# Three up projections of a two-block transformer, with the weights made the stationary operand and high and low tokens multiplied together

## The chip, the cores and the metric

One core of a Trainium2 chip. The metric is device microseconds of one execution, median of several runs.

## What is computed

256 tokens of width 1024, all in float32, pass through two blocks one after the other. The first block has two layers, a pooling layer (a) and a stick-breaking attention layer (b), and each ends in a gated feed-forward part of hidden width 2816. The second block has one layer, which ends in a feed-forward part of hidden width 4096 with a squared relu:

```python
def rmsnorm(x, g):                       # float32, mean over the 1024 columns
    return x * rsqrt(mean(x * x) + 1e-6) * g
def swiglu(h, w_gu, w_down):
    gate, up = jnp.split(h @ w_gu, 2, axis=-1)
    return (jax.nn.silu(gate) * up) @ w_down
# layers a and b:
x = x + swiglu(rmsnorm(x, norm_ffn), w_gu, w_down)       # w_gu (1024, 5632), w_down (2816, 1024)
# last layer:
h = rmsnorm_2(x, norm_mlp)
x = x + jnp.square(jax.nn.relu(h @ w_mlp_in)) @ w_mlp_out    # (1024, 4096), (4096, 1024)
```

Everything else (pooling, memory attention, stick-breaking attention, the two sparse attentions) is not touched by the change.

## The kernel before, in words

**Products in three passes.** Every large product is made from rounded parts. An operand is split into a high part (rounded to `fp32r`) and a low part (the rest), and high x high, high x low and low x high are summed in PSUM (`PASSES`, line 314). Weights come in units of 128 x 2048 (1 MB), numbered through the whole program (`U0`). Unit u goes through a ring of four slots: SyncE loads it (`load`, L337) once unit u-4 has been multiplied (semaphore `s_mm`), ScalarE writes the high part (`split_hi`, L463), VectorE the low part, in place over the loaded data (`split_lo`, L942), and TensorE waits for `s_lo` of that unit. One chunk is 128 rows of the contraction; a unit of an up projection holds 4 chunks x 512 columns, so two units make a block of 512 columns.

**Tokens.** `x_sb` holds x with tokens on partitions. `x_flips` (L1679) transposes it on TensorE into banks 4 to 7; `transposed_hi` and `transposed_lo` scale it by gamma and write `a_hi` and `a_lo` (8 chunks x 256 tokens). The reciprocal rms of a token (`inverse_rms`, L956) is not multiplied in here but later.

**Gated projections** (`gated_pe` L1904, `gated_act` L638, `gated_dve` L1118; 11 blocks in each of layers a and b). A block is 256 gate columns and the 256 up columns that belong to them. Tokens are stationary and weights move: for each chunk, 3 passes x 2 token tiles, 512 columns each, into a pair of banks. Blocks alternate between two pairs (`PAIR`). When a block ends, ScalarE takes the sigmoid of the gate (scale: the rms), VectorE multiplies rms, gate and sigmoid, then rms and up (`times`, L1131) into `mlp_b`. One block later TensorE transposes the result (`flip`, four transposes, L1929), ScalarE writes `h_hi` (L660) and VectorE `h_lo` (L1146). Each of ScalarE's and VectorE's loop bodies first splits both units of the next block and then waits for the block that just ends. The down projection (`wide_job`, L1568) uses `h_hi` and `h_lo` as stationary operands; its two halves of 512 columns are added to x by `add_to_x` (L994). Its first piece stands ahead of the last block's `flip`.

**Last up projection** (`slices_unit` L1876, `up2` L889 and L1450; 8 blocks). Here weights are already stationary, in four slices of 128 columns, and 256 tokens move, so the result lies with hidden columns on partitions and needs no transposes. For each chunk, 3 passes x 4 slices of 256 columns. VectorE takes relu times a row of rms values (`rms_rows`, made by `rms_flips` L1894 and `rms_rows_copy` L633), ScalarE squares it twice (L897, L898), VectorE takes the low part (L1467).

**Order.** Each engine runs its own list in order; the order is written by hand in these functions, with loops over pairs of blocks. `enter_norm` (L496, L1000) writes the steps on ScalarE and VectorE between an output projection and the next up projection; `group_free` (L1538) makes TensorE wait until a pair of banks was emptied, `s_gdve` counts the emptied ones. GpSimd loads the final gamma into the place of `mlp_b` (L410).

Of the kernel before, what the change touches and what calls it, by code (L numbers as in the profile page):

```python
# [15 lines left out]
S = 256  # L16
# [36 lines left out]

# [22 lines left out]
def build(nc, A):  # L77
# [3 lines left out]
    with ctx:  # L81
# [17 lines left out]
        a_hi = place("a_hi", KC * S, f32r)  # L99
        a_lo = place("a_lo", KC * S, f32r)  # L100
# [114 lines left out]
        s_gm = sem("gated_product")  # L215
        s_gh, s_rT, s_rb = sem("hidden_squared"), sem("rms_turned"), sem("rms_rows_ready")
# [27 lines left out]

        def ring(t, u):
            return t[:, (u % NRAW) * UNIT:(u % NRAW + 1) * UNIT]
# [7 lines left out]
        rms_rows = kvm[:, 0:S]  # L254
        memP = {"mem_a": memPA, "mem_b": memPB}
# [137 lines left out]
        def _(pool):  # L393
# [15 lines left out]
            pool.wait_ge(s_mm, U0["b_down"] + 1)  # L409
            pool.dma_start(gfin[:, :], A["final_norm"].partition_broadcast(P)).then_inc(s_gfin, 16)  # L410
# [41 lines left out]
        def _(act):  # L452
# [43 lines left out]
            def enter_norm(norm, prev, set_, dsts, following, rows_first=False):  # L496
# [10 lines left out]
                split_hi(U0[following] + 2)  # L507
                act.wait_ge(s_gdve, emptied(G0[prev] + 1, "dve"))
                squares(norm, x_sb, 1)

# [126 lines left out]

            def gated_act(name, done, norm):  # L638

                def body(bs, i, last=False, final=False, entry=False):  # L640
                    b_of = bs + 2 * i
                    if not last:
                        for q in range(1 if entry else 0, 1 if final else 2):
                            split_hi(U0[name] + 2 * bs + 2 + q, i)
                        if entry:
                            act.wait_ge(s_rst, NORM[norm] + 1)
                        act.wait_ge(s_mm, U0[name] + 2 * bs + 2 + 4 * i)
                        if not isinstance(b_of, int) or b_of >= 2:
                            act.wait_ge(s_gdve, emptied(G0[name] - 1, "dve") + b_of - 1)
                        for T in range(2):  # L650
                            g0 = 1024 * (bs % 2) + 256 * T
                            ins = A_(mlp_a[:, g0:g0 + 256], bank(2 * PAIR[G0[name] + bs] + T, 0, 256), ACT.Sigmoid,  # L652
                                     scale=rst[norm][:, T:T + 1])
                        ins.then_inc(s_sg, 1)
                        if final:
                            split_hi(U0[name] + 2 * bs + 3)
                    if last or not isinstance(b_of, int) or b_of >= 1:
                        b = bs - 1
                        act.wait_ge(s_ht, done + b + 1 + 2 * i)
                        A_(h_hi[:, bass.ds(512 * b + 1024 * i, 512)], bank(4 + b % 2), ACT.Copy).then_inc(s_hhi, 1)  # L660
# [6 lines left out]
                body(11, 0, last=True)  # L667

            enter_norm("a_ffn", "a_out", "a_ffn", [(GCOL["a_norm_ffn"], a_hi)], "a_gu")
# [94 lines left out]
            enter_norm("b_ffn", "b_out", "b_ffn", [(GCOL["b_norm_ffn"], a_hi)], "b_gu", rows_first=True)  # L764
# [124 lines left out]
            def up2(bs, i, qs=(0, 1)):  # L889
# [3 lines left out]
                if isinstance(b_of, int) and bs == 0:  # L893
                    rms_rows_copy(1)
                act.wait_ge(s_gdve, emptied(G0["up2"] - 1, "dve") + b_of + 1)
                at = 1024 * (bs % 2)
                A_(mlp_b[:, at:at + 1024], mlp_a[:, at:at + 1024], ACT.Square).then_inc(s_gh, 1)  # L897
                A_(h_hi[:, bass.ds(1024 * bs + 2048 * i, 1024)], mlp_a[:, at:at + 1024], ACT.Square).then_inc(s_hhi, 1)  # L898
# [33 lines left out]
        def _(dve):  # L932
# [61 lines left out]
            def add_to_x(name, units, nb):  # L994

                half_done(name, nb, units)
                v = x_sb[:, :].rearrange("p (t n) -> p t n", t=2)[:, :, 512 * nb:512 * nb + 512]
                V.tensor_tensor(v, v, pair_banks(PAIR[G0[name] + nb]), ALU.add).then_inc(s_gdve, 1)

            def enter_norm(norm, prev, units, set_, dsts, following, sum_first=False):  # L1000
# [7 lines left out]
                add_to_x(prev, units, 1)  # L1008
                transposed_lo(SET[set_], dsts, (1,))
# [3 lines left out]
                inverse_rms(norm).then_inc(s_rst, 1)  # L1013
# [104 lines left out]
            def gated_dve(name, done, norm):  # L1118
                def body(bs, i, last=False, final=False, entry=False):
                    b_of = bs + 2 * i  # L1120
                    if not last:
                        for q in range(1 if entry else 0, 1 if final else 2):
                            split_lo(U0[name] + 2 * bs + 2 + q, i)
                        dve.wait_ge(s_sg, done + b_of + 1)
                        q = PAIR[G0[name] + bs]
                        g, h = (t[:, 1024 * (bs % 2):1024 * (bs % 2) + 512] for t in (mlp_a, mlp_b))

                        def times(dst, lo, sem_):

                            for T in range(2):  # L1130
                                ins = V.scalar_tensor_tensor(dst[:, 256 * T:256 * T + 256], bank(2 * q + T, lo, lo + 256),  # L1131
                                                             rst[norm][:, T:T + 1], g[:, 256 * T:256 * T + 256],
                                                             ALU.mult, ALU.mult)
                            ins.then_inc(sem_, 1)
                        times(g, 0, s_gm)
                        dve.wait_ge(s_gm, done + b_of + 1)
                        if not isinstance(b_of, int) or b_of >= 2:
                            dve.wait_ge(s_ht, done + b_of - 1)
                        times(h, 256, s_gdve)
                        if final:  # L1140
                            split_lo(U0[name] + 2 * bs + 3)
                    if last or not isinstance(b_of, int) or b_of >= 1:
                        b = bs - 1
                        dve.wait_ge(s_hhi, done + b + 1 + 2 * i)
                        cols = bass.ds(512 * b + 1024 * i, 512)
                        V.tensor_tensor(h_lo[:, cols], bank(4 + b % 2), h_hi[:, cols].bitcast(fp32), ALU.subtract)\  # L1146
                            .then_inc(s_hlo, 1)
# [5 lines left out]
                body(10, 0, final=True)  # L1153
                body(11, 0, last=True)
# [293 lines left out]
            enter_norm("mlp2", "out2", 4, "mlp2", [(GCOL["norm_mlp_2"], a_hi, a_lo)], "up2")  # L1448

            def up2(bs, i, qs=(0, 1)):  # L1450
# [3 lines left out]
                at = 1024 * (bs % 2)  # L1454
# [1063 lines left out]
```

## Time and profile before

| | |
|---|---|
| time, median of 3 runs | 959.85 us (959.75 to 960.16) |
| the profiled execution, its own time | 960.15 us |
| its span in the profile | 958.2 us, mean granted TensorE clock 0.999 |
| TensorE busy | 950.5 us, 5092 products |
| VectorE, ScalarE busy | 578.6 us, 494.6 us |
| DMA | 168.65 MB, 176 GB/s over the span |

The profile is one execution. Busy times of TensorE come from modelled ends of pipelined products, so a row of products overlaps the next; the distance from one start to the next is the safer figure. PE is TensorE, PEld its weight loads, DVE VectorE, ACT ScalarE, POOL GpSimd, SP SyncE.

### The profile page before, as it was taken

How to read it: one execution, taken by the hardware profiler on the slowest of the kernel's cores; microseconds unless marked ns; L12 is line 12 of the kernel's file. 1: busy time of each engine (PE TensorE's matmuls, PEld its weight loads, DVE VectorE, ACT ScalarE, POOL GpSimd, SP SyncE). 2: the span in 40 equal slices, each digit the busy share in tenths (PEclk: the TensorE clock that was granted, in tenths of full speed). 3: DMA queues.
4: the chain of work that ended last, by engine and by line, in shares of the span. 5: the costliest groups of instructions: out<-in, count | busy, mean ns of one | idle time of the engine just before them, and what ended most of it. 6: DMA issues, size and time to landing. Idle time of an engine off the chain costs nothing.

```text
span 958.2 us, 13026 instructions
## 1 busy us (share of the span) xinstructions
PE 950.5 (99%) x5092; PEld 789.9 (82%) x5092; DVE 578.6 (60%) x845; ACT 494.6 (52%) x686; POOL 30.7 (3%) x71
## 2 busy tenths in 40 slices
PE   9999999999999999999999999999999999999997
PEld 6878888888888887888888888877777899998886
DVE  6554766655456366666665447688884676665444
ACT  6754544444346575644444336657685455444333
POOL 0400000000000000000000001000300000000000
PEclk9999999999999999999999999999999999999999
DMA  9715555545545420655545658633234455555551
GB/s 362 233 49 191 187 189 197 178 176 181 212 178 181 171 88 2 220 183 197 190 175 176 221 196 303 221 141 132 89 118 146 176 176 179 186 189 214 182 211 46
DMA packets 25722, 168.65 MB, mean 176 GB/s; under 512 B 2749, under 2 KB 3627, under 8 KB 6475
## 3 DMA queue, kind: packets, MB, share of 16 engines
q1 hardware_dynamic: 24320, 163.39, 48.0%
q0 software_dynamic: 1264, 4.57, 1.2%
q8 instruction: 32, 0.52, 0.2%
q14 instruction: 15, 0.12, 0.0%
q10 hardware_dynamic: 91, 0.04, 0.0%
HBM read 166.91 MB, written 1.08 MB: 175 GB/s over the span
## 4 chain that ended last, share of the span: by engine, by line
PE 99%; DVE 1%; ACT 0%; issue 0%; DVEq 0%
PE ps L1558 74%; PE ps L1888 10%; PE ps L1675 1%; PE ps L2264 1%; PE ps L1929 1%; PE ps L2274 1%; PE ps L2293 1%; PE ps L1797 1%; PE ps L1999 1%; PE ps L1788 1%; PE ps L1691 1%; PE ps L1634 1%; PE ps L1760 0%; PE ps L1837 0%; PE ps L1807 0%; PE ps L2112 0%
## 5 line engine op out<-in xcount | busy, mean ns | idle before, releaser
L945 DVE TENSOR_TENSOR w_both<-raw,w_both 128x2048 fp32r<-128x2048 f32 x149 | 339.5, 2287 | 181.3 <-ACT w_both L468 181.0
L468 ACT ACTIVATE w_both<-raw 128x2048 fp32r<-128x2048 f32 x149 | 284.2, 1916 | 169.4 <-DMA raw<-in_down 42.3
L1558 PE MATMUL ps<-w_both,a_hi 128*128 128x512 f32 (+1 forms) x1248 | 336.9, 391 | 0.0
L1558 PEld LDWEIGHTS ps<-w_both,a_hi 128*128 128x128 f32 x1248 | 228.2, 188 | 46.9 <-issue 2.6
L1558 PE MATMUL ps<-w_both,a_lo 128*128 128x512 f32 (+1 forms) x624 | 190.7, 387 | 0.0
L1558 PE MATMUL ps<-w_both,h_hi 128*128 128x512 f32 x576 | 155.0, 390 | 0.0
L1558 PEld LDWEIGHTS ps<-w_both,a_lo 128*128 128x128 f32 x624 | 116.6, 188 | 24.6
L1558 PEld LDWEIGHTS ps<-w_both,h_hi 128*128 128x128 f32 x576 | 107.6, 188 | 22.0
L1558 PE MATMUL ps<-w_both,h_lo 128*128 128x512 f32 x288 | 88.7, 389 | 0.0
L1888 PE MATMUL ps<-a_hi,w_both 128*128 128x256 f32 x512 | 72.0, 283 | 0.0
L1558 PE MATMUL ps<-w_both,m_hi 128*128 128x512 f32 x256 | 71.5, 400 | 0.0
L652 ACT ACTIVATE mlp_a<-ps,tiny 128x256 f32<-128x256 f32 x44 | 18.5, 471 | 98.6 <-PE ps L1558 98.6
L1888 PEld LDWEIGHTS ps<-a_hi,w_both 128*128 128x128 f32 x512 | 66.1, 192 | 0.1
L1558 PEld LDWEIGHTS ps<-w_both,h_lo 128*128 128x128 f32 x288 | 54.1, 188 | 11.3
L1131 DVE SCALAR_TENSOR_TENSOR mlp_a<-ps,tiny,mlp_a 128x256 f32<-128x256 f32 x44 | 19.3, 479 | 67.8 <-ACT mlp_a L652 67.8
L1558 PEld LDWEIGHTS ps<-w_both,m_hi 128*128 128x128 f32 x256 | 46.7, 188 | 10.7 <-issue 1.8
L1888 PE MATMUL ps<-a_lo,w_both 128*128 128x256 f32 x256 | 41.1, 283 | 0.0
L1558 PE MATMUL ps<-w_both,m_lo 128*128 128x512 f32 x128 | 39.6, 390 | 0.0
L1888 PEld LDWEIGHTS ps<-a_lo,w_both 128*128 128x128 f32 x256 | 35.3, 192 | 0.0
L493 ACT ACTIVATE a_hi<-ps,gam 128x256 fp32r<-128x256 f32 x48 | 18.9, 476 | 27.5 <-PE ps L1675 27.5
L897 ACT ACTIVATE mlp_b<-mlp_a 128x1024 f32<-128x1024 f32 x8 | 8.5, 1059 | 40.9 <-DVE mlp_a L1460 40.9
L1558 PEld LDWEIGHTS ps<-w_both,m_lo 128*128 128x128 f32 x128 | 24.0, 188 | 5.3
(270 smaller groups left out, 789.3 us busy)
## 6 DMA issues: line engine op xcount, KB each, us to landing
raw<-in_a_gu SPq DMA_DIRECT2D x22, 1024.0 KB, 4.8
raw<-in_b_gu SPq DMA_DIRECT2D x22, 1024.0 KB, 4.8
raw<-in_up SPq DMA_DIRECT2D x16, 1024.0 KB, 4.8
raw<-in_down SPq DMA_DIRECT2D x16, 1024.0 KB, 4.7
raw<-in_a_down SPq DMA_DIRECT2D x11, 1024.0 KB, 4.8
raw<-in_b_down SPq DMA_DIRECT2D x11, 1024.0 KB, 4.8
raw<-in_front SPq DMA_DIRECT2D x8, 1024.0 KB, 4.9
raw<-in_gates SPq DMA_DIRECT2D x8, 1024.0 KB, 4.8
```

The source lines that it names most:

```text
L468: A_(ring(w_hi, us)[:, 0:n], ring(raw, us)[:, 0:n], ACT.Copy).then_inc(s_hi, 1)
L493: ins = A_(ch(hi, c), src, ACT.Copy, scale=gam[:, g + c:g + c + 1])
L652: ins = A_(mlp_a[:, g0:g0 + 256], bank(2 * PAIR[G0[name] + bs] + T, 0, 256), ACT.Sigmoid, scale=rst[norm][:, T:T + 1])
L945: V.tensor_tensor(ring(w_lo, us)[:, 0:n], ring(raw, us)[:, 0:n], ring(w_hi, us)[:, 0:n].bitcast(fp32), ALU.subtract).then_inc(s_lo, 1)
L1131: ins = V.scalar_tensor_tensor(dst[:, 256 * T:256 * T + 256], bank(2 * q + T, lo, lo + 256), rst[norm][:, T:T + 1], g[:, 256 * T:256 * T + ...
L1558: ins = MM(ps[:, b + T, 0:wd], chT(parts[ap_], c, T), wp[wp_][:, off:off + wd], start=(c == first and pn == 0), stop=(c == last and pn == 2))
L1634: ins = MM(bank(4 if i == 2 else 2 * PAIR[g + i] + T, 0, hi - lo), chT(parts[ap_], c, T), ring((w_hi, w_lo)[wp_], U0[name] + j)[:, cols], ...
L1675: ins = nc.tensor.transpose(bank(4 + r, S * j + P * T, S * j + P * T + P), src(T)[:, P * c:P * c + P], ident[:, :])
L1691: MM(bank(7, 0, n), pc[:, 0:P], pc[:, 0:n], start=True, stop=True)
L1788: ins = MM(ps[p0:p0 + n, c % 2, 0:S], wgrp[0:96, 192 * k + at - 192 * g:192 * k + at - 192 * g + n], poolT[0:96, S * k:S * k + S], start=( ...
L1797: ins = nc.tensor.transpose(bank(b, S * c + P * T, S * c + P * T + P), src(c, T), ident[:, :])
L1888: ins = MM(bank(2 * PAIR[g] + s // 2, S * (s % 2), S * (s % 2) + S), ring((w_hi, w_lo)[wp_], us)[:, at:at + P], ch(AH[ap_], c), start=(c = ...
```

## The change

All three up projections take one form. Weights are stationary, in four slices of 128 columns, each slice with a bank of its own, so that a block fills four banks and blocks alternate between banks 0 to 3 and 4 to 7. `a_hi` and `a_lo` become two halves of one tile, and one product moves both of them past a high slice: 512 columns, the left 256 of a bank for high tokens, the right 256 for low tokens. The low slice then adds its product with the high tokens to the left half. ScalarE copies the four right halves to `mlp_b` (`corrections`), VectorE adds them to the left halves. In the gated projections VectorE then multiplies the gate by the row of rms values, the gate by up, and the sigmoid in; the transposes go, and the up half's rms is multiplied in when the down projection is added to x. In the last projection the square takes no rms; its square (`rms2`) is multiplied in at the end. The second weight unit's low split moves behind the hidden tile's steps on VectorE. The down projections of a and b move to pairs 2 and 3.

```diff
+PAIRS = [(q,) for q in PAIR]
+QUADS = ("a_gu", "b_gu", "up2")
+            PAIRS[G0[_n] + _k] = ((0, 1), (2, 3))[_k % 2]
+            PAIR[G0[_n] + _k] = 2 + _k
...
@@ gpsimd
             pool.wait_ge(s_mm, U0["b_down"] + 1)
+            pool.wait_ge(s_hlo, 22)
             pool.dma_start(gfin[:, :], ...)
@@ scalar, enter_norm
+                if not squares_first:
                     split_hi(U0[following] + 2)
                 act.wait_ge(s_gdve, emptied(G0[prev] + 1, "dve"))
                 squares(norm, x_sb, 1)
+                if squares_first:
+                    split_hi(U0[following] + 2)
@@ scalar, gated_act
+            def corrections(job, counted, bs, b_of):
+                if not isinstance(b_of, int) or b_of >= 2:
+                    act.wait_ge(s_gdve, emptied(G0[job] - 1, "dve") + b_of - 1)
+                A_(slices(slot(mlp_b, bs % 2)), quad_banks(bs % 2, S, 2 * S), ACT.Copy).then_inc(s_cor, 1)
+                    if entry:
+                        rms_rows_copy(done // 11 + 1)
+                    for q in range(1 if entry else 0, 1 if final else 2):
+                        split_hi(U0[name] + 2 * bs + 2 + q, i)
+                    act.wait_ge(s_mm, U0[name] + 2 * bs + 2 + 4 * i)
+                    if not isinstance(b_of, int) or b_of >= 2:
+                        act.wait_ge(s_hb, done + b_of - 1)
+                    corrections(name, done, bs, b_of)
+                    act.wait_ge(s_gm, done + b_of + 1)
+                    A_(slot(mlp_b, bs % 2, 0, 512), slot(mlp_a, bs % 2, 0, 512), ACT.Sigmoid).then_inc(s_sg, 1)
+                    if final:
+                        split_hi(U0[name] + 2 * bs + 3)
+                    act.wait_ge(s_hb, done + b_of + 1)
+                    A_(h_hi[:, bass.ds(512 * bs + 1024 * i, 512)], slot(mlp_a, bs % 2, 512, 1024), ACT.Copy).then_inc(s_hhi, 1)
@@ scalar, up2
+                act.wait_ge(s_mm, U0["up2"] + 2 * bs + 2 + 4 * i)
+                corrections("up2", 22, bs, b_of)
+                act.wait_ge(s_gh, b_of + 1)
+                A_(h_hi[...], slot(mlp_a, bs % 2), ACT.Copy).then_inc(s_hhi, 1)
@@ vector, add_to_x
+                if name in ("a_down", "b_down"):
+                    for T in range(2):
+                        ins = V.scalar_tensor_tensor(v, bank(2 * PAIR[G0[name] + nb] + T), rst[name[0] + "_ffn"][:, T:T + 1], v,
+                                                     ALU.mult, ALU.add)
@@ vector, enter_norm
+                if following in QUADS:
+                    transposed_lo(SET[set_], dsts, (1,))
+                    add_to_x(prev, units, 1)
...
                 transposed_lo(SET[set_], dsts, (2, 3))
+                if following in ("a_gu", "b_gu"):
+                    inverse_rms(norm).then_inc(s_rst, 1)
                 split_lo(U0[following] + 2)
@@ vector, gated_dve
-                        for q in range(1 if entry else 0, 1 if final else 2):
-                            split_lo(U0[name] + 2 * bs + 2 + q, i)
-                        dve.wait_ge(s_sg, done + b_of + 1)
...
+                    if not entry:
+                        split_lo(U0[name] + 2 * bs + 2, i)
+                    dve.wait_ge(s_cor, done + b_of + 1)
+                    V.tensor_tensor(slices(t), quad_banks(bs % 2, 0, S), slices(c_), ALU.add).then_inc(s_gdve, 1)
+                    dve.wait_ge(s_gdve, emptied(G0[name] - 1, "dve") + b_of + 1)
+                    V.tensor_tensor(slices(g), slices(g), rms_rows.unsqueeze(1).broadcast_to([P, 2, S]), ALU.mult).then_inc(s_gm, 1)
+                    dve.wait_ge(s_gm, done + b_of + 1)
+                    V.tensor_tensor(h, h, g, ALU.mult).then_inc(s_up, 1)
+                    dve.wait_ge(s_up, done + b_of + 1)
+                    dve.wait_ge(s_sg, done + b_of + 1)
+                    V.tensor_tensor(h, h, c_[:, 0:512], ALU.mult).then_inc(s_hb, 1)
+                    split_lo(U0[name] + 2 * bs + 3, i)
+                    dve.wait_ge(s_hhi, done + b_of + 1)
+                    V.tensor_tensor(h_lo[:, cols], h, h_hi[:, cols].bitcast(fp32), ALU.subtract).then_inc(s_hlo, 1)
@@ vector, up2
+                dve.wait_ge(s_cor, 22 + b_of + 1)
+                V.tensor_tensor(slices(t), quad_banks(bs % 2, 0, S), slices(slot(mlp_b, bs % 2)), ALU.add).then_inc(s_gdve, 1)
+                dve.wait_ge(s_gdve, emptied(G0["up2"] - 1, "dve") + b_of + 1)
+                V.scalar_tensor_tensor(t, t, 0.0, t, ALU.max, ALU.mult).then_inc(s_gh, 1)
@@ vector, last_add
-                V.tensor_tensor(v, v, src, ALU.add).then_inc(s_xadd, 1)
+                V.scalar_tensor_tensor(v, src, rms2[:, T:T + 1], v, ALU.mult, ALU.add).then_inc(s_xadd, 1)
@@ tensor
+            def slices_piece(us, i, c, k, which):
+                cols = [slice(512 * (c % 4) + P * s, 512 * (c % 4) + P * s + P) for s in range(4)]
+                for s in which:
+                    MM(bank(4 * k + s).rearrange("p (z n) -> p z n", z=2), ring(w_hi, us)[:, cols[s]], both_parts[:, :, c, :],
+                       start=c == 0, stop=False)
+                for s in which:
+                    ins = MM(bank(4 * k + s, 0, S), ring(w_lo, us)[:, cols[s]], ch(a_hi, c), start=False, stop=c == KC - 1)
+            def slices_block(name, bs, i):
+                for q in range(2):
+                    us = U0[name] + 2 * bs + q
+                    pe.wait_ge(s_lo, us + 1 + 4 * i)
+                    for c in range(4 * q, 4 * q + 4):
+                        ins = slices_piece(us, i, c, bs % 2, range(4))
+                    ins.then_inc(s_mm, 1)
+            def first_block(name, set_, prev, turned=None):
...
+                for c in range(4):
+                    if c == 3:
+                        x_flips(prev, 1)()
+                    need(c)
+                    slices_piece(us, 0, c, 0, halves[0])
...
+                for c in range(4, 8):
+                    need(c)
+                    if c == 6 and turned:
+                        turned()
+                    ins = slices_piece(us + 1, 0, c, 0, range(4))
...
-                mult(0, 0)
-                mult(1, 0)
-                flip(0, 0)
...
+                first_block(name, set_, prev, rms_flips(set_))
+                pe.wait_ge(s_rb, done // 11 + 1)
+                blocks_loop(name, 1, 0)
                 with pe.Fori(0, 4) as i:
...
+                    blocks_loop(name, 2, i)
+                    blocks_loop(name, 3, i)
+                blocks_loop(name, 10, 0)
```

## Rows read from the trace of the kernel before

**Rows 1.** The page: busy time of each engine, and the chain that ended last.

```profile
PE 950.5 (99%) x5092; PEld 789.9 (82%) x5092; DVE 578.6 (60%) x845; ACT 494.6 (52%) x686; POOL 30.7 (3%) x71
...
PE 99%; DVE 1%; ACT 0%; issue 0%; DVEq 0%
```

**Rows 2.** The chain in order of time, layer a's gated stage: start us, us, what.

```profile
118.58 10.92 PE ps L1558 x48
...
209.49 10.92 PE ps L1558 x48
220.84 2.77 PE ps L1558 x12
```

**Rows 3.** The same view, the last up projection.

```profile
786.85 0.22 PE ps L1899 x2
787.07 77.75 PE ps L1888 x648
```

**Rows 4.** Timeline around a gated block's end: start us, us, engine, line, operation [idle before].

```profile
163.44 0.60 PE L1929 MATMUL ps<-ident,mlp_b 128*128 128x128 f32 x4
163.72 0.84 ACT L652 ACTIVATE mlp_a<-ps,tiny 128x256 f32<-128x256 f32 x2 [4.00 <-PE ps L1558]
...
164.59 0.88 DVE L1131 SCALAR_TENSOR_TENSOR mlp_a<-ps,tiny,mlp_a 128x256 f32<-128x256 f32 x2 [2.55 <-ACT mlp_a L652]
...
165.51 0.88 DVE L1131 SCALAR_TENSOR_TENSOR mlp_b<-ps,tiny,mlp_a 128x256 f32<-128x256 f32 x2
...
166.30 0.68 DVE L1146 TENSOR_TENSOR h_lo<-ps,h_hi 128x512 f32 x1
...
166.90 2.28 DVE L945 TENSOR_TENSOR w_both<-raw,w_both 128x2048 fp32r<-128x2048 f32 x1
...
170.42 2.29 DVE L945 TENSOR_TENSOR w_both<-raw,w_both 128x2048 fp32r<-128x2048 f32 x1 [1.24 <-ACT w_both L468]
...
174.79 0.60 PE L1929 MATMUL ps<-ident,mlp_b 128*128 128x128 f32 x4
```

**Rows 5.** Groups of instructions by shape, ScalarE and VectorE: count, busy us, mean ns.

```profile
L660 ACT ACTIVATE h_hi<-ps 128x512 f32 x16 | 9.6, 599 | 0.0
L897 ACT ACTIVATE mlp_b<-mlp_a 128x1024 f32<-128x1024 f32 x8 | 8.5, 1059 | 40.9 <-DVE mlp_a L1460 40.9
...
L740 ACT ACTIVATE sbW<-ps 128x768 f32<-128x768 f32 x6 | 4.8, 795 | 0.2 <-PE ps L2003 0.2
...
L945 DVE TENSOR_TENSOR w_both<-raw,w_both 128x2048 fp32r<-128x2048 f32 x148 | 337.8, 2291 | 181.3 <-ACT w_both L468 181.0
...
L998 DVE TENSOR_TENSOR x_sb<-x_sb,ps 128x1024 f32<-128x1024 f32 x10 | 12.2, 1221 | 23.6 <-PE ps L1558 23.6
...
L1069 DVE TENSOR_TENSOR w_both<-raw,w_both 128x512 fp32r<-128x512 f32 x8 | 5.1, 683 | 0.5 <-ACT w_both L563 0.5
```

**Rows 6.** Timeline, a wait of TensorE for a low split at the start.

```profile
22.69 2.28 DVE L945 TENSOR_TENSOR w_both<-raw,w_both 128x2048 fp32r<-128x2048 f32 x1
...
25.02 0.76 PEld L1558 LDWEIGHTS ps<-w_both,a_hi 128*128 128x128 f32 x4 [0.29 <-DVE w_both L945]
```

**Rows 7.** The page, loads of weights: count, KB each, us from issue to landing.

```profile
raw<-in_a_gu SPq DMA_DIRECT2D x22, 1024.0 KB, 4.8
```

**Rows 8.** Timeline, the entry into layer a's gated stage.

```profile
95.52 1.22 DVE L998 TENSOR_TENSOR x_sb<-x_sb,ps 128x1024 f32<-128x1024 f32 x1 [0.98 <-PE ps L1558]
...
98.05 1.03 PE L1675 MATMUL ps<-ident,x_sb 128*128 128x128 f32 x8
...
101.93 0.64 ACT L477 ACTIVATE xn<-x_sb 128x512 f32<-128x512 f32 x1
...
104.30 0.15 DVE L961 SCALAR_TENSOR_TENSOR tiny<-tiny 128x2 f32<-128x2 f32 x1
...
106.00 0.16 DVE L966 SCALAR_TENSOR_TENSOR tiny<-tiny 128x2 f32<-128x2 f32 x1
```

**Rows 9.** Waits of the weight loads: engine, waited for, us in total, times, longest.

```profile
PEld ps L1558 <- DVE w_both L945: 0.5, 2, 0.3
```

**Rows 10.** Stretch of layer a's gated stage: busy by engine, granted clock, DMA share, GB/s.

```profile
107.00:220.00 113.00, 113.00 (x517) 93.51 (x516) 67.33 (x69) 48.09 (x48) 0.00 (x0) 1.00 0.53 186
```

More of the change, by code:

```diff
@@ L254, in build @@
         rms_rows = kvm[:, 0:S]
+        rms2 = tiny[:, 212:214]
         memP = {"mem_a": memPA, "mem_b": memPB}
@@ L641, in body @@
                     b_of = bs + 2 * i
-                    if not last:
-                        for q in range(1 if entry else 0, 1 if final else 2):
[L644 to L656, printed above, removed]
@@ L1118, in gated_dve, with body @@
             def gated_dve(name, done, norm):
-                def body(bs, i, last=False, final=False, entry=False):
+                def body(bs, i, entry=False):
                     b_of = bs + 2 * i
-                    if not last:
-                        for q in range(1 if entry else 0, 1 if final else 2):
-                            split_lo(U0[name] + 2 * bs + 2 + q, i)
-                        dve.wait_ge(s_sg, done + b_of + 1)
[L1125 to L1147, printed above, removed]
@@ L1538, in group_free, with pair_free @@
             def group_free(g):
-                before = [h for h in range(g) if PAIR[h] == PAIR[g]]
+                for q in PAIRS[g]:
+                    pair_free(g, q)
+            def pair_free(g, q):
+                before = [h for h in range(g) if q in PAIRS[h]]
                 if before:
@@ new lines, in slices_block @@
+            def slices_block(name, bs, i):
[6 more added lines that the diff above has]
+            def first_block(name, set_, prev, turned=None):
+                need, us, g = normed(set_), U0[name], G0[name]
+                left = PAIR[G0[prev]]
+                halves = [(2 * q, 2 * q + 1) for q in (left, 1 - left)]
+                pair_free(g, left)
+                pe.wait_ge(s_lo, us + 1)
+                for c in range(4):
[3 more added lines that the diff above has]
+                    slices_piece(us, 0, c, 0, halves[0])
+                pair_free(g, 1 - left)
+                for c in range(4):
+                    ins = slices_piece(us, 0, c, 0, halves[1])
+                ins.then_inc(s_mm, 1)
+                pe.wait_ge(s_lo, us + 2)
+                for c in range(4, 8):
[3 more added lines that the diff above has]
+                    ins = slices_piece(us + 1, 0, c, 0, range(4))
+                ins.then_inc(s_mm, 1)
@@ L1904, in gated_pe @@
             def gated_pe(name, done, set_, prev):
-                need = normed(set_)
-                def mult(bs, i):
-                    b_of = bs + 2 * i
-                    if isinstance(b_of, int):
-                        group_free(G0[name] + bs)
-                    else:
-                        pe.wait_ge(s_gdve, emptied(G0[name] - 1, "dve") + b_of - 1)
-                    start = isinstance(b_of, int) and bs == 0
-                    for q in range(2):
-                        block_unit(U0[name] + 2 * bs + q, i, q, G0[name] + bs, AH,
-                                   before={2: x_flips(prev, 1)} if start and q == 0 else None,
-                                   need=need if start else None)
@@ L1919, in flip @@
-                def flip(bs, i, bound=False):
-                    b_of = bs + 2 * i
-                    pe.wait_ge(s_gdve, emptied(G0[name] - 1, "dve") + b_of + 1)
-                    if not isinstance(b_of, int) or b_of >= 2 or done:
-                        if not (isinstance(b_of, int) and done + b_of < 2):
-                            pe.wait_ge(s_hlo, done + b_of - 1)
-                    h = mlp_b[:, 1024 * (bs % 2):1024 * (bs % 2) + 512]
-                    for c in range(2):
-                        for T in range(2):
-                            ins = nc.tensor.transpose(bank(4 + bs % 2, S * c + P * T, S * c + P * T + P),
-                                                      h[:, 256 * T + P * c:256 * T + P * c + P], ident[:, :])
-                    ins.then_inc(s_ht, 1)
```

137 lines of the change are left out of this document (58 added, 79 removed).

## The prediction

> **What bounds the kernel now.** I read the page first: the tensor engine (PE) is busy 99% of the span, and 99% of the chain that ended last is its work [rows 1]. So only what PE issues, or what makes PE wait, moves the time. Next I read that chain in order of time for the stages that change. In the gated stage a block is 48 products of 512 columns in 10.92 us, 227.5 ns each, and a block begins every 11.36 us (from the second block's row to the last: 90.91 us over 8 blocks) [rows 2]. The 0.44 us between is the four transposes of the hidden tile. In the last up projection 648 products of 256 columns take 77.75 us, 120.0 ns each [rows 3]. So a product costs its columns plus about 13 ns, and weight loads are hidden at either width.
>
> The timeline around a block's end then shows why PE never waits [rows 4]. PE issues the transposes of an earlier hidden tile at 163.44, when block and products end. ScalarE (ACT) reads the finished bank 0.28 us later, VectorE (DVE) follows. But the split of the weights that PE needs next is already in hand: DVE finishes one unit at 169.18 and the second at 172.71, both before the next block ends at 174.79. The later split is 2.08 us ahead of that end, and PE wants its unit only half a block later still.
>
> **Part 1, the product streams.** A chunk of the contraction was 6 products of 512 columns (gated), or 12 of 256 (up). It becomes 4 of 512 and 4 of 256: the same 3,072 columns. A block of 8 chunks is 32 x 0.2275 + 32 x 0.1200 = 11.12 us. A gated block with its transposes took 11.36, so 11 blocks in each of two layers save 22 x 0.24 = 5.3 us. Two transposes of the rms row are new in each of these layers, 0.22 us each time [rows 3]: back 0.4, leaving 4.9. The up projection took 96 x 0.120 = 11.52 a block and saves 8 x 0.40 = 3.2, and its own rms transposes go (0.2). Streams alone: 960.15 - 8.3 = 951.8 us.
>
> One price here is not in the trace: the moving operand of the new 512-wide product is two runs of 256, one from the high tokens and one from the low. From below it costs what a contiguous 512 does, 227.5 ns; from above what two separate products do, 240.0. I take the lower, since the column count is the same; the upper end is for the range.
>
> **Part 2, the split that moves.** Before, DVE's loop makes both low weight halves of the next block, then turns to the block that just ended. After, it makes the first, then waits for the corrections copied by ACT, does add, norm, gate times up and sigmoid, and only then makes the second low half (unit 2b+3). DVE runs in order, so this unit is ready a whole chain after block b ends; PE needs it half a block after that end, at 5.56 us. Counted from the issue of the block's last product:
> - PE's end to ACT's start: 0.28 [rows 4].
> - ACT copies four half banks, 1024 elements. 512 from PSUM take 0.599 and 768 take 0.795 [rows 5], so 0.991 by that slope; the same size from SBUF takes 1.059 [rows 5]. I take 1.00, with both as ends.
> - Handed to DVE 0.03 later (164.56 to 164.59 [rows 4]); the add over 1024 elements 1.22 [rows 5].
> - Three steps of 512 elements, 0.68 each [rows 5], each behind a wait of 0.04 on DVE's own semaphore (165.47 to 165.51 [rows 4]): 2.16. ACT's sigmoid, about 0.6 by the 512 row, lies beside gate times up.
> - The split, 2.29 [rows 5], starting 0.08 before the third step's modelled end, as after the hidden tile at 166.90 [rows 4].
> - DVE to PE: 0.05 (24.97 to 25.02 [rows 6]).
>
> Sum: 0.28 + 1.00 + 0.03 + 1.22 + 2.16 - 0.08 + 2.29 + 0.05 = 6.95 us. PE stands 6.95 - 5.56 = 1.39 us in the middle of blocks 1 to 10 of each layer, and once before the second unit of the down projection, whose first unit covers only 24 x 0.2275 = 5.46: 1.49. Per layer 15.4, for both 30.8 us.
>
> On the copy's price the Trainium skill (ScalarE: Activation LUTs, What ACT_TABLE_LOAD costs) gives an instruction with immediate operands 186 ns plus 0.833 ns an element. That would be 1.04 us here, an estimate from the page, and the sum would be 0.9 us longer; the trace's PSUM rows rise by 0.77 ns an element, and I go by them.
>
> **What queues behind the wait.** On DVE: the hidden tile's low part and the first split of the next block, after the late split: 0.68 + 2.29 more, so ready by about 9.9 us, before the new block end at 12.5: hidden. On ACT: two weight splits of 1.9 us each behind the hidden copy, done at about 9.3: hidden. The sync engine's loads keep their order; 1 MB lands 4.8 us after issue [rows 7], and the load for the late unit is issued at a block's end, so its high half is there long before. The bank release moves: PE's block b+2 waits for DVE's add, about 2.5 us after the end of b, with a block of 11 us between: nothing. GpSimd's load of the final gamma waits for the layer's last hidden part, some 2 us later than before, with most of the down projection in front of its use: nothing.
>
> **Part 3, entries and exits.** At a layer's entry the flips of the second half of x come 3 half chunks (2.08 us) after the output projection instead of 12 products (2.73). DVE's add begins 0.28 and ends 1.50 us after it (95.52 + 1.22), against flips at 98.05 [rows 8]; with 2.08 there are 0.5 us left. The rms is now needed in block 0. DVE's inverse took from 104.30 to 106.16 with squares started at 101.93 [rows 8]; the squares now start some 2.5 us sooner, so it ends near 102.7, against PE's need near 104.4: 1.7 us of cover. The two scaled adds after the down projections are two DVE steps of 512 (1.3 us) for one of 1.22, with PE's next flips 1.82 us (8 products) after the half: still covered. If that cover is gone each costs 0.1. The last block of the up projection keeps both splits ahead of its chain, as before, so its chain (0.28, two ACT copies of 1.0, three DVE steps of 1.22 and hand-overs, about 6.2 us) stays under 11.12.
>
> **The sum.** Against the profiled execution's own 960.15 us (span 958.2 and 1.95 around it; 0.3 above the median of the runs): -4.9 - 3.4 + 30.8 = +22.5, **982.6 us**, some 2.3% slower. Half a block on PE can't hide a chain that has a split in it, and what the transposes gave is less.
>
> **The rivals.** *The late split is covered (faster).* Its place is the wait for the second unit in each gated block; its price is the 30.8 us. It decides at a chain of 5.56 us: below that the streams alone stand, 951.8 us; a chain of about 5.93 breaks even (8.3 over 22 waits is 0.38). It needs 1.0 us less than the rows give. Three all-SBUF steps at twice the rate would do it, but 512 elements from SBUF take 683 ns and 2048 take 2291, with no faster form in the trace [rows 5].
>
> *The wide product goes as two.* Then 12.5 ns on 32 products: 0.40 a block, of which the half before the wait is hidden. Block 0 and ten second halves are 2.4 a layer, the up projection 3.2: 8.0 more, 990.6 us. For it speaks only that no row has such an operand.
>
> *The clock falls in the waits.* Now PE waits for a split 0.5 us in all [rows 9], and the granted clock in the gated stage is 1.00, 2.4 GHz [rows 10]. If each new wait sent PE to 1.2 GHz for the second half, that half would double: 22 x 5.56 = 122 us more, about 1105. Against it: PE works 11 of every 12.5 us. The Trainium skill (TensorE: Matmul & The Clock Gate, HAM oscillation) tells of a kernel whose PE waited on a transfer in every tile and fell to the lower clock each time. No row here shows a wait of this size, so the trace neither bears the rule out nor denies it; its waits were longer than mine.
>
> *The change doesn't do what it says.* The columns of a block stay 24,576, so "one product for high and low" saves no streaming in either case; that is in the sum already.
>
> **How the numbers follow.** Forecast 0.74; wide product as two 0.13; clock 0.04; covered split 0.07; a half-covered one that ends even 0.02. So slower 0.91, same 0.02, faster 0.07, where 0.2% (1.9 us) is about what a measurement of this kernel can tell from no change. The low end: a hand-over of 0.20 in place of 0.28 takes 22 x 0.08 = 1.8, a little overlap among the DVE steps 0.1 a chain, 2.2: 978. The high end: wide products as two, 990.6, plus the copy at its SBUF price (1.3) and another 0.05 a chain for added waits (1.1): 993.
>
> **What would show it.** In the profile after, PE's chain should break in the middle of each gated block with DVE's split as what released it, some 22 waits near 1.4 us, and blocks 12.5 us apart; PE's share of the span should fall by about 3 points. Stretches of the up projection should show 11.1 us a block and no waits. If blocks begin 11.1 us apart, the chain was shorter than I counted; if the granted clock falls, the third rival holds; if up blocks take 11.5, the wide product goes as two.

## The result, and the profile after

The changed kernel takes 993.03 us (median of 4 runs, 992.35 to 994.0) against 960.0 us (4 runs, 959.75 to 960.77) for the kernel before: a ratio of 1.0344, with a 95% interval of 1.0332 to 1.0356. The profiled execution took 992.35 us with a span of 990.6, so against the profiled execution of before, 960.15, it is 32.2 us longer. The forecast was 22.5 longer; the measured time lies just above the range, which ends at 993.

The page after, its busy times and the shares of the chain that ended last (to hold against [rows 1]):

```profile
PE 950.9 (96%) x5102; PEld 786.4 (79%) x5102; DVE 622.0 (63%) x858; ACT 513.6 (52%) x687; POOL 30.6 (3%) x71
...
PE 83%; DVE 12%; ACT 3%; issue 2%; ACTq 0%; DVEq 0%
```

The chain was PE's work at 99% before. Now DVE and ACT hold 15% of it: PE is waiting. The view of waits of the kernel after says for what (engine, tile and line that waited, what released it: us in total, times, longest; PEld is PE's weight loads):

```profile
PEld ps L1914 <- DVE w_both L967: 30.9, 20, 1.6
PE ps L1914 <- DVE w_both L967: 26.9, 20, 1.4
...
PEld ps L1590 <- DVE w_both L967: 6.2, 4, 2.9
PE ps L1590 <- DVE w_both L967: 4.9, 2, 2.4
```

L1914 is the wide product of the new blocks, L967 DVE's split, L1590 the down projection. So there are 20 waits inside gated blocks and 2 large ones at the down projections, 22 as forecast; in the blocks they sum to 30.9 us, 1.55 each. One round of it in the chain that ended last of the kernel after, in order of time (start, length, engine, tile, line):

```profile
131.84 0.93 PE ps L1914 x4
132.77 0.49 PE ps L1917 x4
...
133.44 1.03 ACT mlp_b L666
...
134.59 1.24 DVE mlp_a L1167
...
135.85 0.70 DVE mlp_a L1169
...
136.58 0.70 DVE mlp_a L1171
...
137.38 0.54 issue
137.92 2.29 DVE w_both L967
...
140.26 1.20 PE ps L1914 x4
```

A block's last products end at 133.26 (132.77 + 0.49). The corrections are copied, added, scaled and multiplied, and only then the late unit is split; PE takes up the second half of the next block at 140.26, 7.0 us after the block's end. It had the 5.6 us of that block's first half to do meanwhile. (The 0.54 us of "issue" are time of DVE's third step: the split starts before the end that the profile gives that step.) The timeline of another block of the kernel after (start, length, engine, line, operation, tile written and read, shape, and in brackets the idle time before it and its releaser) shows every length of the chain:

```profile
171.67 1.09 PE L1914 MATMUL ps<-a_both,w_both 128*128 128x512 f32 x4
...
172.03 1.03 ACT L666 ACTIVATE mlp_b<-ps 128x1024 f32<-128x1024 f32 x1 [3.96 <-PE ps L1917]
...
173.09 1.23 DVE L1167 TENSOR_TENSOR mlp_a<-ps,mlp_b 128x1024 f32<-128x1024 f32 x1 [4.39 <-ACT mlp_b L666]
...
174.34 0.69 DVE L1169 TENSOR_TENSOR mlp_a<-mlp_a,kvm 128x512 f32<-128x512 f32 x1
...
175.07 0.69 DVE L1171 TENSOR_TENSOR mlp_a<-mlp_a 128x512 f32<-128x512 f32 x1
...
175.81 0.69 DVE L1174 TENSOR_TENSOR mlp_a<-mlp_a,mlp_b 128x512 f32<-128x512 f32 x1
...
176.42 2.28 DVE L967 TENSOR_TENSOR w_both<-raw,w_both 128x2048 fp32r<-128x2048 f32 x1
...
178.76 1.20 PE L1914 MATMUL ps<-a_both,w_both 128*128 128x512 f32 x4 [1.32 <-DVE w_both L967]
...
179.22 2.28 DVE L967 TENSOR_TENSOR w_both<-raw,w_both 128x2048 fp32r<-128x2048 f32 x1
...
184.48 1.09 PE L1914 MATMUL ps<-a_both,w_both 128*128 128x512 f32 x4
```

Here a block's first product starts at 171.67, its second half at 178.76, and the next block at 184.48: 7.09 and 5.72 us, 12.81 for the block. Over blocks 1 to 10 of the first gated layer it is (235.69 - 107.54)/10 = 12.82 us, of the second (552.58 - 424.26)/10 = 12.83.

A window of the kernel after, about one such block with its 64 products (its length, then busy time and count of PE, PEld, DVE, ACT and POOL, then granted clock, DMA share and GB/s):

```profile
120.28:132.77 12.49, 11.17 (x64) 9.55 (x63) 8.31 (x7) 5.90 (x5) 0.00 (x0) 1.00 0.48 168
```

PE is busy 11.17 of 12.49 us and the granted clock stays 1.00, 2.4 GHz. And the end of the last gated block, where the down projection begins, in the timeline of the kernel after:

```profile
235.69 1.09 PE L1590 MATMUL ps<-w_both,h_hi 128*128 128x512 f32 x4
...
239.47 1.90 ACT L489 ACTIVATE w_both<-raw 128x2048 fp32r<-128x2048 f32 x1
...
239.67 0.69 DVE L1174 TENSOR_TENSOR mlp_a<-mlp_a,mlp_b 128x512 f32<-128x512 f32 x1
...
241.40 2.29 DVE L967 TENSOR_TENSOR w_both<-raw,w_both 128x2048 fp32r<-128x2048 f32 x1 [1.04 <-ACT w_both L489]
...
243.75 0.50 PE L1590 MATMUL ps<-w_both,h_hi 128*128 128x512 f32 x1 [2.43 <-DVE w_both L967]
```

Here DVE itself stood, 1.04 us, for a high half that ACT made only from 239.47. The first unit's 24 products cover 5.46 us of the 8.06 from 235.69 to 243.75, so PE stood 2.60 us.

In the last up projection the chain that ended last of the kernel after shows no wait at all, only the chunks one behind the other:

```profile
889.92 0.93 PE ps L1914 x4
...
891.32 0.93 PE ps L1914 x4
...
895.53 0.93 PE ps L1914 x4
...
896.93 76.21 PE ps L1590 x336
```

From 889.92 to the first product of the down projection at 896.93 are 5 chunks, 1.402 us each by these rows, 1.4035 over the whole stage. A block of 8 is 11.23 us, against 11.52 before and 11.12 forecast.

### The profile page after: what moved, and what is told of

Same layout as the page of the kernel before. It is cut to its first block, busy times and chain, and to the rows that moved or that the text cites. A ratio compares the mean times of both kernels' runs of the same rounds, so it can differ in the third digit from the quotient of the medians.

```text
span 990.6 us, 13081 instructions
## 1 busy us (share of the span) xinstructions
PE 950.9 (96%) x5102; PEld 786.4 (79%) x5102; DVE 622.0 (63%) x858; ACT 513.6 (52%) x687; POOL 30.6 (3%) x71
## 4 chain that ended last, share of the span: by engine, by line
PE 83%; DVE 12%; ACT 3%; issue 2%; ACTq 0%; DVEq 0%
PE ps L1590 46%; PE ps L1914 16%; PE ps L1917 8%; DVE w_both L967 5%; DVE mlp_a L1167 3%; ACT mlp_b L666 2%; DVE mlp_a L1169 2%; PE ps L1707 1%; DVE mlp_a L1171 1%; PE ps L2301 1%; PE ps L2311 1%; PE ps L2330 1%; PE ps L1829 1%; PE ps L2036 1%; PE ps L1820 1%
## 5 line engine op out<-in xcount | busy, mean ns | idle before, releaser
L967 DVE TENSOR_TENSOR w_both<-raw,w_both 128x2048 fp32r<-128x2048 f32 x149 | 339.1, 2286 | 154.3 <-ACT w_both L489 154.1
L1914 PE MATMUL ps<-a_both,w_both 128*128 128x512 f32 x960 | 266.2, 397 | 26.9 <-DVE w_both L967 26.9
L1914 PEld LDWEIGHTS ps<-a_both,w_both 128*128 128x128 f32 x960 | 163.1, 189 | 52.0 <-DVE w_both L967 30.9
L1590 PE MATMUL ps<-w_both,a_both 128*128 128x512 f32 (+1 forms) x816 | 191.0, 388 | 0.0
L1590 PEld LDWEIGHTS ps<-w_both,a_both 128*128 128x128 f32 x816 | 146.8, 188 | 31.1 <-issue 2.6
L1917 PEld LDWEIGHTS ps<-a_both,w_both 128*128 128x128 f32 x960 | 148.8, 189 | 21.5
L1590 PE MATMUL ps<-w_both,h_hi 128*128 128x512 f32 x576 | 154.8, 390 | 4.9 <-DVE w_both L967 4.9
L1917 PE MATMUL ps<-a_both,w_both 128*128 128x256 f32 x960 | 154.4, 281 | 0.0
L1590 PEld LDWEIGHTS ps<-w_both,h_hi 128*128 128x128 f32 x576 | 107.6, 188 | 27.8 <-DVE w_both L967 5.7
L1590 PE MATMUL ps<-w_both,h_lo 128*128 128x512 f32 x288 | 88.7, 389 | 0.0
L1167 DVE TENSOR_TENSOR mlp_a<-ps,mlp_b 128x1024 f32<-128x1024 f32 x22 | 26.9, 1225 | 95.8 <-ACT mlp_b L666 95.8
L666 ACT ACTIVATE mlp_b<-ps 128x1024 f32<-128x1024 f32 x30 | 30.8, 1026 | 103.0 <-PE ps L1917 103.0
L1590 PE MATMUL ps<-w_both,m_hi 128*128 128x512 f32 x256 | 71.5, 400 | 0.0
L1590 PEld LDWEIGHTS ps<-w_both,h_lo 128*128 128x128 f32 x288 | 54.1, 188 | 11.3
L1590 PEld LDWEIGHTS ps<-w_both,m_hi 128*128 128x128 f32 x256 | 46.7, 188 | 10.7 <-issue 1.8
L1590 PE MATMUL ps<-w_both,m_lo 128*128 128x512 f32 x128 | 39.6, 390 | 0.0
L681 ACT ACTIVATE mlp_b<-mlp_a 128x512 f32<-128x512 f32 x22 | 13.9, 634 | 45.6 <-DVE mlp_a L1169 45.6
L514 ACT ACTIVATE a_both<-ps,gam 128x256 fp32r<-128x256 f32 x48 | 18.9, 475 | 25.4 <-PE ps L1707 25.4
L1590 PEld LDWEIGHTS ps<-w_both,m_lo 128*128 128x128 f32 x128 | 24.0, 188 | 5.3
L1005 DVE SCALAR_TENSOR_TENSOR a_both<-ps,gam,a_both 128x256 fp32r<-128x256 f32 x48 | 20.2, 477 | 9.6 <-ACT a_both L514 9.5
```

The costliest lines, as they stand in the source:

```text
L514: ins = A_(ch(hi, c), src, ACT.Copy, scale=gam[:, g + c:g + c + 1])
L666: A_(slices(slot(mlp_b, bs % 2)), quad_banks(bs % 2, S, 2 * S), ACT.Copy).then_inc(s_cor, 1)
L681: A_(slot(mlp_b, bs % 2, 0, 512), slot(mlp_a, bs % 2, 0, 512), ACT.Sigmoid).then_inc(s_sg, 1)
L967: V.tensor_tensor(ring(w_lo, us)[:, 0:n], ring(raw, us)[:, 0:n], ring(w_hi, us)[:, 0:n].bitcast(fp32), ALU.subtract).then_inc(s_lo, 1)
L1005: ins = V.scalar_tensor_tensor(ch(lo, c), src, gam[:, g + c:g + c + 1], h, ALU.mult, ALU.subtract)
L1167: V.tensor_tensor(slices(t), quad_banks(bs % 2, 0, S), slices(c_), ALU.add).then_inc(s_gdve, 1)
```

## The experiments

Theory: the late split stands behind a chain that starts at PE's own block end, on an engine that runs in order, so half a block cannot cover it. All kernels but that of the late split alone are cut from the changed one, and none leaves out any of its work. Ratios are to the kernel before, measured on the same chip, with 95% intervals. Line numbers shift by two or so among them.

**Both splits ahead of the chain.** DVE makes the second low half at once behind the first, ahead of its wait for the corrections; ACT makes both high halves first in the last block too.

```
-                    for q in range(1 if entry else 0, 1 if final else 2):
+                    for q in range(1 if entry else 0, 2):
                         split_hi(U0[name] + 2 * bs + 2 + q, i)
...
-                    if final:
-                        split_hi(U0[name] + 2 * bs + 3)
...
                         split_lo(U0[name] + 2 * bs + 2, i)
+                    split_lo(U0[name] + 2 * bs + 3, i)
                     c_, t = slot(mlp_b, bs % 2), slot(mlp_a, bs % 2)
...
                     V.tensor_tensor(h, h, c_[:, 0:512], ALU.mult).then_inc(s_hb, 1)
-                    split_lo(U0[name] + 2 * bs + 3, i)
```

> The changed kernel with one thing undone: VectorE makes both low weight halves of the next block before it turns to the block that ends, as the kernel before did; ScalarE makes the last high half (unit 23) ahead of its wait too. If the waits come from the late split, all 22 go: ten blocks a layer fall from 12.80 us to 8 chunks of 1.40 us, 11.23, which is 15.7 us, and the wait before the down projection's second unit (2.65 us and about 0.1 of restart) goes: 18.4 a layer, 36.9 in all, so about 956 us, slightly faster than before (960). If the waits come from four banks a block (PE held until the banks two blocks back are emptied), nothing changes: 990 or more. If the wide product costs what two separate ones do, blocks come at 11.5 us and the time at about 962.

Measured: 954.92 us (5 runs), ratio 0.9945 (0.9932 to 0.9959). It beats both kernels. In its timeline both splits are one row of two, done at 174.96, while ACT copies the corrections:

```profile
170.47 4.49 DVE L965 TENSOR_TENSOR w_both<-raw,w_both 128x2048 fp32r<-128x2048 f32 x2 [0.98 <-ACT w_both L489]
...
174.62 1.03 ACT L666 ACTIVATE mlp_b<-ps 128x1024 f32<-128x1024 f32 x1 [2.37 <-PE ps L1915]
...
175.76 1.22 DVE L1166 TENSOR_TENSOR mlp_a<-ps,mlp_b 128x1024 f32<-128x1024 f32 x1 [0.80 <-ACT mlp_b L666]
```

DVE stands 0.80 us for that copy, so the splits do not hold the add up, and the chain behind it has a whole block to be done in. The waits of its weight loads on splits are those of the kernel before [rows 9]:

```profile
PEld ps L1588 <- DVE w_both L965: 0.5, 2, 0.3
```

So the position of the late splits, DVE's and ACT's last one, is the whole loss: from 954.92 to 993.03, 38.1 us; without it the change gains 5.1.

**ACT's last high half first.** Only the ACT part of the edit above; DVE's late split stays.

```
-                    for q in range(1 if entry else 0, 1 if final else 2):
+                    for q in range(1 if entry else 0, 2):
                         split_hi(U0[name] + 2 * bs + 2 + q, i)
...
-                    if final:
-                        split_hi(U0[name] + 2 * bs + 3)
```

> The changed kernel with only ScalarE's last high half (unit 23) moved ahead of its wait; VectorE's late split stays. If the down projection's wait of 2.65 us is longer than the block waits because VectorE has to wait for that high half (1.04 us idle in the trace), it falls to about 1.55 us in each layer: 2.2 us in all, 990.8 us. If it is something else, 993.0 stays.

Measured: 990.06 us, ratio 1.031 (1.0296 to 1.0324), 3.0 below the changed kernel. The waits of this run:

```profile
PEld ps L1912 <- DVE w_both L965: 30.9, 20, 1.6
...
PEld ps L1588 <- DVE w_both L965: 3.9, 4, 1.7
```

The 20 waits in the blocks are untouched to the digit; those at the down projections fell from 6.2 to 3.9. From a down projection's first product to its second unit it is now 6.93 us (236.09 to 243.02) in place of 8.06, so 2.3 us for both layers; 3.0 is the difference of the medians, and the two profiled executions are 1.8 apart (992.35 and 990.53). The other 35.1 of the 38.1 us are DVE's late split.

**The split at three places in the chain.** With ACT's edit kept, the line `split_lo(U0[name] + 2 * bs + 3, i)` is moved up to stand behind the add, behind the scaling by the rms, or behind gate times up (in the changed kernel it stands behind the multiplication by the sigmoid, one step later still). Three places are marked below; each kernel has one of them.

```
                     V.tensor_tensor(slices(t), quad_banks(bs % 2, 0, S), slices(c_), ALU.add).then_inc(s_gdve, 1)
+                    split_lo(U0[name] + 2 * bs + 3, i)
                     dve.wait_ge(s_gdve, emptied(G0[name] - 1, "dve") + b_of + 1)
                     V.tensor_tensor(slices(g), slices(g), rms_rows.unsqueeze(1).broadcast_to([P, 2, S]), ALU.mult).then_inc(s_gm, 1)
+                    split_lo(U0[name] + 2 * bs + 3, i)
                     dve.wait_ge(s_gm, done + b_of + 1)
                     V.tensor_tensor(h, h, g, ALU.mult).then_inc(s_up, 1)
+                    split_lo(U0[name] + 2 * bs + 3, i)
                     dve.wait_ge(s_up, done + b_of + 1)
...
-                    split_lo(U0[name] + 2 * bs + 3, i)
```

Behind gate times up:

> As the kernel with the last high half first (990.1 us), but the late split one step earlier, behind gate times up. If a block is the chain up to the split plus the half that follows it, it is 0.36 + 1.03 + 0.07 + 1.24 + 2 x 0.72 + 2.29 - 0.08 + 0.06 = 6.41 and 5.72 for the second half with its restart, 12.13 us against 11.23 without waits: 20 x 0.90 and twice 1.05 before the down projection, 20 us over the 954.9 of both splits first: about 975 us. If only the order of the two (split before or after the hidden tile) counts, it falls to the 964 of the two earlier places.

Measured: 973.98 us, ratio 1.0143 (1.0127 to 1.0158). One step out of the chain gives back 16.1 of 990.06, or 0.73 us at each of the 22 places: a step of 0.69 and 0.04 of hand-over. The waits of this run:

```profile
PEld ps L1912 <- DVE w_both L965: 16.2, 20, 0.9
```

Behind the scaling:

> One step later than the split behind the add: behind the multiplication by the rms row, chain about 5.67 us against 5.62. Waits of 0 to 0.1 us: 956 to 960 us. If the steps cost in proportion (no point that decides), it would stand halfway, near 970 or more.

Measured: 963.83 us, ratio 1.0039 (1.0024 to 1.0054). Behind the add:

> As the kernel with the last high half first, but the late split stands right behind the add of the corrections. The chain to it is then 0.36 + 1.03 + 0.07 + 1.24 + 2.29 - 0.08 + 0.06 = about 4.95 us, less than half a block (5.62): if half a block is the point that decides, there is no wait left and the time is about 956 to 957 us, as with both splits first. If VectorE's whole work after a block's end matters, it stays near 991.

Measured: 963.98 us, ratio 1.004 (1.0025 to 1.0055). Both miss: three steps fewer in the chain, or two, come to the same, 9 us above the kernel with both splits first, and over the kernel before, where a gain was expected. The waits of the weight loads of the run with the split behind the add:

```profile
PEld ps L1912 <- DVE w_both L965: 5.4, 12, 0.8
...
PEld ps L1588 <- DVE w_both L965: 2.3, 4, 0.9
PEld ps L1912 <- issue: 1.2, 2, 0.8
```

Now there are 12 waits in the blocks where there were 20, and they are 0.8 us at most. The chain that ended last of that run, in order of time, shows that it is another wait:

```profile
176.95 1.03 ACT mlp_b L666
...
179.24 2.28 DVE w_both L965
181.52 0.61 DVE mlp_a L1168
...
182.16 0.71 DVE mlp_a L1170
...
182.89 0.70 DVE mlp_a L1173
...
184.29 1.88 ACT w_both L489
186.19 2.30 DVE w_both L965
...
188.53 1.21 PE ps L1912 x4
```

The late split now is done at 181.52, 0.7 us before PE takes up that half block at 182.21. But it pushes the three steps behind it back by 2.28 us, and ACT's copy of the hidden tile with them; ACT's split of the first unit of the block after next starts only at 184.29, DVE's at 186.19, and PE begins on it at 188.53. From the copy's start that is 11.58 us, and 0.36 more from the issue of the last product (171.67 to 172.03 in the timeline above): about 11.9, where an undisturbed block lasts 11.23 and PE began the block between them at once. So PE stands at every second block or so, at its beginning instead of its middle. This is the queue that the prediction had called hidden with 9.9 us against 12.5. In the changed kernel it took 9.8 (171.67 to 179.22 + 2.28, in the timeline above), which would fit an undisturbed 11.23 as well. The new place makes it 11.9: ACT's split of that unit, which in the changed kernel ran from 177.18 beside DVE's late split, now runs behind it, and DVE stands 0.99 us for it. The three rows make up 8.4 of the 9.1 us (5.4, 2.3 less the 0.5 of before, and 1.2 that is put down to issue at the same products).

**The late split alone, on the kernel before.** There DVE's chain is short: it waits for ACT's sigmoid and does a few scaled steps.

```
-                        for q in range(1 if entry else 0, 1 if final else 2):
+                        for q in range(1 if entry else 0, 1):
                             split_lo(U0[name] + 2 * bs + 2 + q, i)
...
                         times(h, 256, s_gdve)
-                        if final:
-                            split_lo(U0[name] + 2 * bs + 3)
+                        split_lo(U0[name] + 2 * bs + 3, i)
```

> The kernel before with only VectorE's second split moved behind its own hidden steps. Its chain is short: 0.28 + 0.84 + 0.03 + 0.88 + 0.04 + 0.88 - 0.09 + 2.29 + 0.05 = 5.2 us, under half a block of 5.46 plus the 0.36 of the transposes. If a late split costs only what its chain exceeds half a block, nothing changes: 960.0 us. If a split behind the block's end costs by itself, some us are added.

Measured: 960.14 us, ratio 0.9998 (0.9989 to 1.0008). The late split in the timeline of this run:

```profile
166.16 2.28 DVE L945 TENSOR_TENSOR w_both<-raw,w_both 128x2048 fp32r<-128x2048 f32 x1
```

It is done at 168.44, 5.1 us after the block's end at 163.30, and PE comes to that unit at 169.21. So a late split by itself costs nothing; it costs where the new chain, from the copy of 1024 elements to the sigmoid's step, stands before it.

**What a chunk costs.** With both splits first the time is 954.92, where the sum of the streams gave 951.8. Two edits on that kernel ask why. In the first, the high and low tokens of a chunk lie side by side, so that the wide product reads one run of 512 instead of two of 256:

```
-        a_hi, a_lo = a_both[:, 0:KC * S], a_both[:, KC * S:2 * KC * S]
+        a_hi, a_lo = 0, 1
...
+            if isinstance(t, int):
+                return a_both[:, 2 * c * S + t * S:2 * c * S + t * S + S]
...
-                    MM(bank(4 * k + s).rearrange("p (z n) -> p z n", z=2), ring(w_hi, us)[:, cols[s]], both_parts[:, :, c, :],
+                    MM(bank(4 * k + s), ring(w_hi, us)[:, cols[s]], a_both[:, 2 * c * S:2 * c * S + 2 * S],
```

> Both splits first (954.9 us), and the high and low tokens of a chunk lie side by side, so that the wide product's moving operand is one run of 512 and not two of 256. If the 13.5 ns by which a chunk of 8 products exceeds 4 x 227.5 + 4 x 120.0 (1403.5 against 1390) come from the two runs, they go: 240 chunks, 3.2 us, 951.7 us. If not, 954.9 stays.

Measured: 954.68 us, ratio 0.9944 (0.993 to 0.9957): no difference from 954.92, so two runs cost what one does. In the second, wide and narrow products take turns:

```
                 for s in which:
                     MM(bank(4 * k + s).rearrange("p (z n) -> p z n", z=2), ring(w_hi, us)[:, cols[s]], both_parts[:, :, c, :],
                        start=c == 0, stop=False)
-                for s in which:
                     ins = MM(bank(4 * k + s, 0, S), ring(w_lo, us)[:, cols[s]], ch(a_hi, c), start=False, stop=c == KC - 1)
```

> Both splits first (954.9 us), but wide and narrow products alternate within a chunk: 8 changes of width instead of 2. If the 13.5 ns a chunk come from changes of width, they become 54: 240 x 40 ns, 9.7 us more, about 964.6 us. If not, 954.9 stays.

Measured: 955.76 us, ratio 0.9954 (0.9939 to 0.9969). Against 954.92 that is 0.8 us, at the edge of what the intervals tell apart. But it is the sum of two larger differences that go opposite ways. Windows over 8 gated blocks and over 5 blocks of the last up projection (columns as in the window above) show them, for the kernel with both splits first

```profile
118.13:207.94 89.81, 89.81 (x514) 78.48 (x513) 68.18 (x57) 47.22 (x40) 0.00 (x0) 1.00 0.53 187
791.32:847.45 56.13, 56.13 (x323) 49.05 (x321) 40.84 (x26) 28.47 (x20) 0.00 (x0) 1.00 0.53 187
```

and for this one:

```profile
119.00:209.45 90.45, 90.45 (x515) 78.48 (x513) 68.17 (x57) 47.23 (x40) 0.00 (x0) 1.00 0.52 186
793.61:849.08 55.47, 55.47 (x323) 48.52 (x322) 40.87 (x26) 28.50 (x20) 0.00 (x0) 1.00 0.54 189
```

A gated block goes from 11.23 to 11.31 us, a block of the last up projection from 11.23 to 11.09: 10 ns more a chunk in one stage, 16 ns less in the other, for the same six more changes of width. In the last up projection a chunk then takes 1.387 us, no more than its forecast. So the number of changes of width is not what sets a chunk's price.

## Why the prediction was right and where it was wrong

**Right: the mechanism, its place and its count.** PE stands at the second half of blocks 1 to 10 of both gated layers and at the second unit of both down projections, for DVE's split, while the up projection has no wait and the clock stays at 1.00. PE's share fell from 99 to 96%. The rivals fell: the wide product as two by up blocks of 11.23 us in place of 11.5 and by the one-run kernel, the fallen clock by the window, the covered split by 1.5 us of chain (7.09 against 5.56). On the clock, the Trainium skill (TensorE: Matmul & The Clock Gate, HAM oscillation) describes a kernel whose clock fell in its waits, which were longer; here waits of 1.4 us in blocks of 12.8 didn't bring that about. The entries cost about what was forecast: block 0 took 12.26 us (95.28 to 107.54), where the forecast's 11.12, its 0.22 for the rms row's transposes and 0.80 for the flips of x (97.36 to 98.16) make 12.14, and there is no wait at the rms row. One reading was too wide: "no faster form in the trace" holds for [rows 5] alone, since a step with one tensor (TENSOR_SCALAR, L1523 of the kernel before) took 554 ns for 640 elements. The three new steps took 0.69 us each, where 0.68 was forecast.

**Wrong: the size, 9.7 us of +32.2.** Three terms of the sum were too small:

- *The wait in a block, 1.39.* Measured by blocks, it is 12.82 - 11.23 = 1.59: 20 x 0.20 = 4.0 us. The chain was 7.09 in place of 6.95 in the block shown (6.9 to 7.2 over the twenty): PE's end to ACT 0.36 for the 0.28 of [rows 4], the copy 1.03 for 1.00, and the add with its hand-over 1.25 for 1.22. And PE's second half takes 5.72 us where half of 11.23 is 5.61: about 0.1 is lost when PE starts again, which the sum left out. The copy's form in the kernel after, by groups (elements, count, sum and mean ns, idle time before):

```profile
L666 ACT ACTIVATE mlp_b<-ps 128x1024 f32<-128x1024 f32 x30 | 30.8, 1026 | 103.0 <-PE ps L1917 103.0
```

  1026 ns is nearer to the 1.04 us that the estimate from the Trainium skill's ScalarE page (ScalarE: Activation LUTs, What ACT_TABLE_LOAD costs) gave than to the slope of the trace's rows; 0.03 us was at stake in a chain.

- *The wait at the down projection, 1.49.* Measured 2.60, so 2 x 1.11 = 2.2 us. The failing sentence is "its high half is there long before". It is true of the late units that blocks 1 to 10 use: ACT makes both splits ahead of its wait for the block before. But at the end of block 10 ACT's second split stands behind the sigmoid, and DVE waited 1.04 us for it. The kernel with ACT's last split first takes that 1.1 us away again in each layer.

- *The chunk, 1.390.* Measured 1.4035 us, 13.5 ns more; 240 chunks are 3.2 us. The two old prices, 227.5 and 120.0 ns, don't add up where both kinds stand in one chunk in groups of four. The two runs are not the cause, nor is the number of changes of width; what is stays open, and nothing further was tried on it.

These are 4.0 + 2.2 + 3.2 = 9.4 of the 9.7 us. The range's high end held the wide product as two (8.0 us), which didn't come, and not the restart or the last block's order on ACT, which did. That its 993 lies so near the measured time is luck.

**What the change would have gained.** The product streams save 5.1 us of the 8.3 forecast, since the chunk's 3.2 go off. They can be had: with both splits ahead of the chain.

## What to carry to other kernels

Where an in-order engine both feeds the bottleneck and cleans up behind it, each producer placed behind the clean-up is late by the whole clean-up, counted from the bottleneck's own end of block, and has only what lies until its use to hide in. Before placing it, write the sum for every place, and for each place also the sum of what it pushes back: in the middle of the chain the second unit was early, and the first unit of a later block was late instead. A sum of what queues holds for one place only: the 9.9 us of the first unit became 11.9 when the late split moved, because what had run beside it then ran behind it.

## What the runs showed that was not expected

A wait on PE costs more than the idle time: the half block after it took 5.72 us in place of 5.61. A chunk of four products of 512 columns and four of 256 took 1.4035 us where the same products among their own kind give 1.390; with wide and narrow in turn it took 1.413 in the gated stage and 1.387 in the last up projection, and no run shows why the stages differ. And a product whose moving operand lies in two runs of 256 took the same time as one with 512 in a row (954.92 and 954.68 us for the whole kernels).
